# Sigmoids from tanh, attention steps in another order, and softmax sums inverted during the recurrence, in a hybrid attention and RWKV-7 encoder layer

## The edit

- The sigmoids of the preparation become `tanh` of half the argument. With T the tanh, sigmoid = (1 + T) / 2; the halves go into later steps: the decay constant is halved, the scan adds 1 at each step, `kfac` takes halved parameters from a new tile `halves`, and `kka` becomes (T + 1) * kk, moved from GpSimd to VectorE, with its half in `xb`. The gate's sigmoid becomes a tanh and a copy.
- `values` moves from the end of the maxima into the shifts of group 0; the preparation is spread over fewer steps, so that it ends ahead of `row` of group 1; fronts and solve start earlier.
- `normal` no longer inverts: VectorE copies the unnormalised heads, ScalarE copies one row of sums into the tile `ring`, and SP stores it in DRAM. In the recurrence GpSimd's queue loads all sums as 128x16, VectorE inverts them (in round pair 3), the inverses go to DRAM and come back broadcast, and GpSimd multiplies `branches` by them.

```diff
-    C = DECAY_SCALE
+    C = DECAY_SCALE / 2
...
-        def sigmoids(tile, base, off):
+        def tanhs(tile, base, off):
             for b in range(parts):
                 ins = act.activation(tile[:, b * TB:(b + 1) * TB], PR[:, off + b * TB:off + (b + 1) * TB],
-                                     ACT.Sigmoid, bias=par_of(base + b, p))
+                                     ACT.Tanh, scale=0.5, bias=half_of(base + b, p))
...
-                ins = dve.tensor_tensor_scan(cum_s[:, t], ones_s[:, :], sig_s[:, t], 0.0, ALU.mult, ALU.add)
+                ins = dve.tensor_tensor_scan(cum_s[:, t], ones_s[:, :], sig_s[:, t], 0.0, ALU.add, ALU.add)
...
-            pool_prep.done(pool.tensor_tensor(both(al_s), both(al_s), over(kk_s), ALU.mult), u, "kka")
...
-            done(dve.tensor_tensor(sig_s[:, 0:w], cum_s[:, 0:w], sig_s[:, 0:w], ALU.subtract), "before")
+            done(dve.scalar_tensor_tensor(out=sig_s[:, 0:w], in0=cum_s[:, 0:w], scalar=-1.0, in1=sig_s[:, 0:w],
+                                          op0=ALU.add, op1=ALU.subtract), "before")
+        if piece == 8:
+            done(dve.scalar_tensor_tensor(out=each(al_s), in0=each(al_s), scalar=1.0, in1=both(kk_s), op0=ALU.add, op1=ALU.mult), "kka")
...
             act_did("eb")
-            pool_did("kka")
-            done(dve.tensor_tensor(out("b"), each(al_s), each(eb_s), ALU.mult), "xb")
+            mine("kka")
+            pool_did("kdir")
+            done(dve.scalar_tensor_tensor(out=out("b"), in0=each(al_s), scalar=0.5, in1=each(eb_s),
+                                          op0=ALU.mult, op1=ALU.mult), "xb")
...
+                dve.tensor_scalar(const.halves[:, :, :], const.par[:, :, :], 0.5, None, ALU.mult).then_inc(const.halved, 1)
...
-        ATTEND += [("max", 0, t) for t in range(NT)] + [("values", i) for i in range(NT // 2)] + [("row", 0)]
-        ATTEND += [("shift", 0, kt) for kt in range(NT)] + [("parts", 1)]
+        ATTEND += [("max", 0, t) for t in range(NT)] + [("row", 0)]
+        for kt in range(NT):
+            ATTEND.append(("shift", 0, kt))
+            if 1 <= kt <= NT // 2:
+                ATTEND.append(("values", kt - 1))
+        ATTEND.append(("parts", 1))
...
-        NORMED, PREPARED = ATTEND.index(("parts", 0)), ATTEND.index(("shift", 1, NT - 4))
+        NORMED, PREPARED = ATTEND.index(("parts", 0)), ATTEND.index(("row", 1))
         FRONTS, SENDS = Begin.FRONTS, Begin.SENDS
-        BEGIN = {("shift", 1, NT - 3): FRONTS[0] + SENDS[0] + FRONTS[1] + SENDS[1], ("shift", 1, NT - 1): FRONTS[2],
-                 ("sum", 1, 0, 0): FRONTS[3], ("sum", 1, 0, 1): Begin.SOLVE}
+        BEGIN = {("shift", 1, 1): FRONTS[0] + SENDS[0], ("shift", 1, 2): FRONTS[1] + SENDS[1], ("shift", 1, 4): FRONTS[2],
+                 ("shift", 1, 5): FRONTS[3], ("shift", 1, NT - 1): Begin.SOLVE}
...
+                def attend(what, u, *i):
+                    if what == "normal" and i[0] == NG - 1:
+                        sp.wait_ge(den_ready, (u + 1) * NG)
+                        sp.dma_start(const.den[u * GH:(u + 1) * GH, :].rearrange("h n -> (h n)").unsqueeze(0), k_att[den_row(u), :])\
+                            .then_inc(const.den_out, 16)
...
-                            act.activation(gd_s[:, :], gd_s[:, :], ACT.Sigmoid).then_inc(lora_ready, 1)
+                            act.activation(gd_s[:, :], gd_s[:, :], ACT.Tanh, scale=0.5).then_inc(gate_tanh, 1)
+                            act.wait_ge(gate_tanh, 1)
+                            act.activation(gd_s[:, :], gd_s[:, :], ACT.Copy, scale=0.5, bias=0.5).then_inc(lora_ready, 1)
...
+                    if what == "normal":
+                        g = i[0]
+                        act.wait_ge(summed, u * NG + g + 1)
+                        q = den_row(u)
+                        act.activation(k_att[q, g * TG:(g + 1) * TG], bank(third, g)[q, :], ACT.Copy).then_inc(den_ready, 1)
...
-                        dve.reciprocal(rec, bank(third, g)[HD:P, :]).then_inc(norm_step, 1)
...
-                            ins = dve.tensor_tensor(br_s[h % 2 * HD:h % 2 * HD + HD, h // 2, :], bank(third, g)[0:HD, cols],
-                                                    rec[:, cols], ALU.mult)
-                        ins.then_inc(norm_step, 1)
+                            ins = dve.tensor_copy(br_s[h % 2 * HD:h % 2 * HD + HD, h // 2, :], bank(third, g)[0:HD, cols])
+                        ins.then_inc(copied, 1)
...
+                    def invert(r):
+                        if r == 4:
+                            pool.wait_ge(const.den_out, 16 * GROUPS)
+                            pool.dma_start(den_s[:, :], by_row(const.den)).then_inc(den_in, 16)
+                        if r == 8:
+                            pool.wait_ge(den_inverted, 1)
+                            pool.dma_start(by_row(const.rec), den_s[:, :]).then_inc(rec_out, 16)
+                        if r == 10:
+                            pool.wait_ge(rec_out, 16)
+                            for h in range(2):
+                                pool.dma_start(rec_s[half(h), :, :], const.rec.rearrange("(a q) n -> q a n", q=2)[h].unsqueeze(0)
+                                               .broadcast_to([HD, KW, TB])).then_inc(rec_in, 16)
+                        if r == 14:
+                            pool.wait_ge(rec_in, 32)
+                            attended = const.branches[:, 0:KW, :]
+                            pool.tensor_tensor(attended, attended, rec_s, ALU.mult)
...
                     def turn(r, what):
                         if what == "X":
+                            invert(r)
...
+                        if m == 3 and n == 0 and part == "T":
+                            dve.wait_ge(den_in, 16)
+                            dve.reciprocal(den_s[:, :], den_s[:, :]).then_inc(den_inverted, 1)
```

More of the change, by code:

```diff
@@ L156, in __init__ @@
         self.rkh, self.ka1 = a.sb("rkh", [P, PAIRS]), a.sb("ka1", [P, PAIRS])
+        self.halves, self.halved = a.sb("halves", [P, NPAR, PAIRS]), a.ctx.enter_context(a.nc.semaphore("co_halved"))
         self.u_stored = [a.ctx.enter_context(a.nc.semaphore(f"co_u_stored{i}")) for i in range(2)]
+        self.den, self.rec = (a.nc.dram_tensor(m, [HEADS, TB], F32, kind="Internal").ap() for m in ("den", "rec"))
+        self.den_out = a.ctx.enter_context(a.nc.semaphore("co_den_out"))
         self.rstd_own = a.nc.dram_tensor("rstd_own", [P, TB], F32, kind="Internal").ap()
@@ L210, in preparation @@
     dve_prep = Steps(sem("dve_prep"), units(
-        ["kkraw", "cum", "mid", "end", "clamp", "invert", "spread", "kk", "kfac", "centre", "before", "xa", "xb", "xk"],
-        ["kkraw", "cum", "mid", "end", "clamp", "invert", "spread", "kk", "kfac", "centre", "before", "kb", "rb",
+        ["kkraw", "cum", "mid", "end", "clamp", "invert", "spread", "kk", "kfac", "centre", "before", "kka", "xa", "xb", "xk"],
+        ["kkraw", "cum", "mid", "end", "clamp", "invert", "spread", "kk", "kfac", "centre", "before", "kka", "kb", "rb",
          "xr", "xa", "xb", "xk", "bonus"]))
@@ L216, in preparation @@
         ["sig", "al", "square", "norm", "g", "vt", "er", "ea", "eb"]))
-    pool_prep = Steps(sem("pool_prep"), units(["kdir", "kka"], ["kdir", "kka"]))
+    pool_prep = Steps(sem("pool_prep"), units(["kdir"], ["kdir"]))
     pe_prep = Steps(sem("pe_prep"), units(["xw", "xa", "sumsq", "turnn", "turnv"],
                                           ["xw", "xa", "sumsq", "xg", "turnn", "turnv", "sumrb"]))
-    par_of = lambda n, p: par_s[:, n, p:p + 1]
+    par_of, half_of = (lambda n, p: par_s[:, n, p:p + 1]), (lambda n, p: const.halves[:, n, p:p + 1])
     def load(sp, u, tile, block, loaded):
@@ L280, in act_piece @@
             pe_did("xw")
-            done(sigmoids(sig_s, W0 if OWN else W0_PRE, 0), "sig")
+            if u == 0 and not OWN:
+                act.wait_ge(const.halved, 1)
+            done(tanhs(sig_s, W0 if OWN else W0_PRE, 0), "sig")
         if piece == 1:
@@ L287, in act_piece @@
             pe_did("xa")
-            done(sigmoids(al_s, A0 if OWN else A0_PRE, 2 * TB if OWN else 0), "al")
+            done(tanhs(al_s, A0 if OWN else A0_PRE, 2 * TB if OWN else 0), "al")
         if piece == 2:
@@ L637, in project @@
         u_ps = [a.ps(f"u_ps{i}") for i in range(BANKS)]
+        const.branches = br_s
         ones_in, const_in, par_ready = sem("ones_in"), sem("const_in"), sem("par_ready")
@@ L864, in _ @@
                 dve.tensor_scalar(const.rkh[:, :], const.par[:, R_K, :], 0.5, None, ALU.mult)
-                dve.tensor_scalar(const.ka1[:, :], const.par[:, K_A, :], -1.0, 1.0, ALU.mult, ALU.add).then_inc(par_ready, 1)
+                dve.tensor_scalar(const.halves[:, :, :], const.par[:, :, :], 0.5, None, ALU.mult).then_inc(const.halved, 1)
+                dve.tensor_scalar(const.ka1[:, :], const.par[:, K_A, :], -0.5, 1.0, ALU.mult, ALU.add).then_inc(par_ready, 1)
                 dve.wait_ge(par_ready, 1)
@@ L1028, in _ @@
                 begin.load(sp)
```

(8 more changed lines are left out.)

16 lines of the change are left out of this document (7 added, 9 removed).

## The program it belongs to

```python
u = rms_norm(x, ln_mix_pre) @ w_in
attn = axial_gqa_attention(q, k, v)             # 8 heads in 2 groups: softmax(q k / 8) v
z = centred_shift_mix(u[..., OFF_R:OFF_GATE], shift_mu)
w_log = -softplus(-(w0 + tanh(wd) @ w_up)) - 0.5
decay = exp(-exp(w_log))                        # = exp(-exp(-0.5) * sigmoid(w0 + ...))
a = sigmoid(a0 + ad @ a_up)                     # per direction
g = sigmoid(gd) @ g_up
kk = normalised(k * k_k)
k_dir = k * (1.0 + (a - 1.0) * k_a)
y = scan(r, decay, k_dir, v, -kk, kk * a)       # forwards and backwards
rw = (norm(y) + bonus) * g
merged = gate0 * (attn @ w_branch0) + gate1 * (rw @ w_branch1)
x = x + rms_norm(merged @ w_out)                # and then the feed-forward part
```

## The kernel as it stood

| | us |
|---|---|
| median of 3 runs | 1014.49 (1014.41 to 1016.67) |
| the profiled execution, its own time | 1014.58 |
| its span, core 4, the slowest | 1012.8 |
| spans of the 8 cores | 998.5 to 1012.8 |
| TensorE busy | 884.6 (87%) |
| VectorE busy | 637.7 (63%) |
| ScalarE busy | 395.4 (39%) |
| GpSimd busy | 127.1 (13%) |

### Profiler output for the unedited kernel

How to read it: one execution, slowest core, us unless ns; L and a number is a source line. 1 busy time by engine, 2 the same in 40 slices (tenths; PEclk the granted TensorE clock), 3 DMA queues, 4 the chain that set the end, 5 groups by cost and what they waited for, 6 DMA issues and landing times. The chain is left out here.

```text
span 1012.8 us, 16773 instructions; the slowest of 8 cores (998.5 to 1012.8 us)
## 1 busy us (share of the span) xinstructions
PE 884.6 (87%) x6646; PEld 810.5 (80%) x6646; DVE 637.7 (63%) x1379; ACT 395.4 (39%) x732; POOL 127.1 (13%) x98
## 2 busy tenths in 40 slices
PE   5999989989367859589999989998999799999995
PEld 4899979979134435479888888897999799999995
DVE  5733584767566684675667786633768686666444
ACT  4423352544337242123333322323654454444441
POOL 4311040232511010001000000000000200000001
PEclk9999897999659989798999999995999899999998
DMA  6514241431500000111111111301556445555551
GB/s 156 147 40 167 80 138 51 137 129 43 149 27 29 28 1 25 45 29 30 30 29 30 30 29 30 119 20 38 188 170 187 125 150 185 188 186 174 196 172 42
DMA packets 59893, 95.44 MB, mean 94 GB/s; under 512 B 26788, under 2 KB 37604, under 8 KB 59688
## 3 DMA queue, kind: packets, MB, share of 16 engines
q1 hardware_dynamic: 59656, 93.85, 30.4%
q0 software_dynamic: 160, 0.52, 0.2%
HBM read 81.12 MB, written 12.45 MB: 92 GB/s over the span
## 5 line engine op out<-in xcount | busy, mean ns | idle before, releaser
L87 PE MATMUL fi_b<-fi_h_hi,fi_whi 128*128 128x256 f32 x480 | 140.1, 292 | 9.1 <-DVE fi_h_lo L2037 9.1
L87 PE MATMUL pr_u_ps<-pr_h_hi,pr_whi 128*128 128x258 f32 x456 | 138.1, 303 | 4.0 <-DVE pr_wlo L822 2.2
L87 PE MATMUL fi_b<-fi_h_hi,fi_wlo 128*128 128x256 f32 x480 | 138.4, 288 | 0.0
L87 PE MATMUL fi_b<-fi_h_lo,fi_whi 128*128 128x256 f32 x480 | 138.2, 288 | 0.0
L87 PE MATMUL pr_u_ps<-pr_h_lo,pr_whi 128*128 128x258 f32 x456 | 133.0, 292 | 0.0
L87 PE MATMUL pr_u_ps<-pr_h_hi,pr_wlo 128*128 128x258 f32 x456 | 132.8, 291 | 0.0
L2027 DVE TENSOR_TENSOR fi_wlo<-spare,fi_whi 128x1024 fp32r<-128x1024 f32 (+1 forms) x100 | 119.3, 1197 | 12.9 <-ACT fi_whi L1931 9.8
L1931 ACT ACTIVATE fi_whi<-spare 128x1024 fp32r<-128x1024 f32 (+1 forms) x100 | 103.2, 1034 | 27.7 <-PE fi_b L87 22.9
L87 PEld LDWEIGHTS fi_b<-fi_h_hi,fi_whi 128*128 128x128 f32 x480 | 94.6, 197 | 10.4 <-issue 5.9
L87 PEld LDWEIGHTS pr_u_ps<-pr_h_hi,pr_whi 128*128 128x128 f32 x456 | 91.0, 200 | 6.8 <-DVE pr_wlo L822 2.5
L87 PEld LDWEIGHTS fi_b<-fi_h_hi,fi_wlo 128*128 128x128 f32 x480 | 94.9, 198 | 0.0
(11 more groups left out here) (324 smaller groups left out, 2009.0 us busy)
## 6 DMA issues: line engine op xcount, KB each, us to landing
spare<-w_rest SPq DMA_DIRECT2D x92, 512.0 KB, 4.4
pr_w<-w_in SPq DMA_DIRECT2D x21, 512.0 KB, 4.5
uT<-branches SPq DMA_DIRECT2D x9, 512.0 KB, 2.9
pp_work<-xT SPq DMA_DIRECT2D x16, 258.0 KB, 4.2
blocks_a<-rf_abk SPq DMA_DIRECT2D x12, 256.0 KB, 2.4
spare<-w_rest SPq DMA_DIRECT2D x8, 384.0 KB, 3.7
blocks_a<-rw_abk SPq DMA_DIRECT2D x8, 256.0 KB, 2.4
pp_up<-up_pre SPq DMA_DIRECT2D x4, 384.0 KB, 5.1
```

Of the source, the lines that this page charges most:

```text
L87: mm = pe.matmul(out, w[a](k), x[b](k), start=start and k == 0 and part == 0, stop=stop and k == kt - 1 and part == 2)
```

## A guess before measuring

TensorE bounds projection, recurrence and last stage; in the shared stage the order of handing work between engines does. 10.6 us (shared stage) + 1.3 (projection) = 11.9 off 1014.58 gave 1002.7 us, range 991 to 1012.

## Timing with the edit

Faster: a run takes 1.7% less time than it did.

The changed kernel takes 998.55 us (median of 4 runs, 997.87 to 1000.29) where the kernel before took 1014.49 on the same chip (median of three runs, 1014.41 to 1016.67): ratio 0.983, 95% interval 0.980 to 0.986, some 16 us. A fourth run of the kernel before fell into a slower state of the chip (1074.57 us) and is not compared. The profiled execution took 1000.29 us; its cores span 983.7 to 998.5 us, 990.9 on their mean, against 1006.4 before. The forecast was 1002.7 us, so the gain is about 4 us larger than the 11.9 forecast.

A forecast was written before the change was run, and what follows sets the result against it.

The forecast's parts named there:

- The stage: Shared stage, core 4: TensorE resumes in the recurrence at 402.7 instead of 413.35, 10.6 us gained.
- The shifts of group 0: Attention shifts in the shared stage, carrying preparation and value turns: 30.5 us, low bound 23.5.
- the way to row 0: Shared stage up to the end of group 0's row products: forecast at 295.8 us, before 303.30.
- the way from row to row: Shared stage, group 0's row products to group 1's: forecast 71.7 us, the latter ending near 367.
- The projection: Projection: removing the load at 222.04, ahead of sigmoids for which TensorE waited 3.4 us, gains 1.3 us.
- The recurrence at nothing: Recurrence: GpSimd's transfers and product and the small inversion cost nothing; 3 us if a `Z` comes late once.
- No wait on `Z` of GpSimd: Sign expected in the changed profile: TensorE does not wait for GpSimd's `Z` in the recurrence.
- The rival of the Trainium skill: Table loads: a switch costs some 2.66 us in total, 4.1 us more gained, 998.6 us; chance 0.01.
- The chains that add: Shared stage: preparation waits stop attention too, +27.5, 1030.2 us; signs include group 1's row after 376; chance 0.04.
- units that keep their pace: Shared stage: preparation units keep 27.5 us each, 1012.7 us, no change; chance 0.12.
- hidden loads: Table loads: neither wait shrinks, as ScalarE is late for another reason, +3.9, 1006.6 us; chance 0.09.
- chains that hide each other better: Shared stage: shifts take 7.0 us less and maxima 4.0 less, 991.7 us; chance 0.10.

The follow-up runs named there:

- five kernels with sigmoids: The kernel before, and it with only the reordering, only the deferred inversion, both, or only kka moved to VectorE; the four variants' ratios 0.998, 0.993, 0.999, 0.999.
- nine with tanh: All kernels whose sigmoids are made from tanh: the changed kernel, its repeat and variants, and the kernel before with tanh alone or with one other part; ratios 0.979 to 0.994.
- no_inversion: Changed kernel still storing the sums, without loading, inverting, spreading or multiplying them in the recurrence; mean span -18.6 us against the kernel before, ratio 0.980.
- r_alone: Kernel before with only the reordering, sigmoids and in-stage inversions kept; 39 table loads, mean span -0.1 us, ratio 0.998.
- kka_on_vectore: Kernel before with only the product kka moved from GpSimd to VectorE, sigmoids kept; mean span -3.2 us, ratio 0.999.

## Looking back

### Why the prediction came out as it did

- **The stage: right, and its parts nearly so.** On core 4 the forecast had 29.7 us to row 0, 71.7 to row 1, 19.3 to the sums, 14.3 and 1.6; measured are 31.7, 69.6, 18.6, 13.9 and 1.4. The shifts of group 0 took 28.8 us in place of 30.5. So the sum is 1.4 us better than forecast, with some luck: the way to row 0 was 2.0 us too short, in part because the row products took 3.57 us and not the 2.78 of the earlier trace rows, and the way from row to row 2.1 too long. On the mean of the cores the stage gained 13.9 us in place of 10.6: core 4 was one of those with the shortest way from row to row before (56.9 us, others up to 61.1, with the second row's products at 3.5 us in place of the 1.91 of the earlier trace rows), and in the changed kernel the cores lie closer together (68.1 to 70.3). Taking one core for all was worth about 2 us.
- **The projection: the term that was mis-sized.** The step said that the load at 222.04 stands ahead of the wait of 3.4 us, and priced it at its length, 1.3 us, with nothing for `kka`. The five kernels with sigmoids end the projection at 261.2 on their mean, the nine with tanh at 258.2: 3.0 us. The step left out what the wait did to the clock behind it and what GpSimd's product did to VectorE ahead of it.
- **The recurrence at nothing: right**, shown by no_inversion. "No wait on `Z` of GpSimd" was missed by 0.8 us: TensorE, now back 1.4 us behind the last sum and not 6.4, waits so long for the first `Z` (0.3 us before). It waits as long in no_inversion, so the deferred work isn't the cause.
- **The price of a load.** The rival of the Trainium skill, page "ScalarE: Activation LUTs", section "What ACT_TABLE_LOAD costs", a drain of 1.38 us beside the load itself, gave 998.6 us, which is what was measured. The trace speaks against it all the same. In r_alone a function ends at 296.46, the load runs from 296.47 and the next function begins at 297.76; that is 1.30 us for a whole switch. Nine more loads, with GpSimd's product, make the way between the rows 13.1 us longer, at most 1.45 each. By that section nine switches would come to some 24 us, an estimate from its 2.66 us each. The number agreed by chance.
- **What the argument did not see.** It priced the three parts as a sum. They are not one: the order needs tanh, and the order and the deferral share a gain. The sum came out since all three were there.
- The chains that add, units that keep their pace, hidden loads, chains that hide each other better: none came. The row of group 1 was over at 360.6, 101.3 us into the stage; 376 on the forecast's time line is 109.9. The shifts of group 0 took 28.8 us, not the 23.5 of their low bound.

### What to carry to other kernels

Before reordering work of two kinds on ScalarE, look at their tables: an order that interleaves them is worth what its table loads leave of it (here -7.5 us of the stage without them, +2.9 with them), and a function from the same table (tanh for a sigmoid, its halves folded into later steps) is what opens the order. A load matters where an engine waits behind it and not by count: the seven that tanh removed, with a product off GpSimd, gave 6 us, and fourteen more gave nothing. Price a wait of TensorE by its length and by the clock behind it, and average marks over all cores before trusting a term of 2 us.

### What the hardware showed beyond expectation

- TensorE's clock falls behind one wait of a few us in an otherwise full stretch: behind 3.37 us without a product it ran its products at 1.2 GHz from 219.87 to 225.18 us on core 1, and so on five of eight cores, not on three with the same wait. Behind 2.6 us (kka_on_vectore) it fell on five of eight too; behind the 1.2 us of the nine kernels with tanh it fell on none.
- The sixteen row products took 1.91 us where the clock was full and 3.57 where it was half, and on some cores a time between the two; behind the wait of 3.5 us for the join of group 1 it was half on all eight cores of the changed kernel.
- The inversion of 64x512 numbers takes 3.36 us and that of 128x16 0.25; one of 128x256, as many numbers as 64x512, takes 1.75 (the last stage of either kernel). What counts in these rows is the length of the row and not how many partitions it fills. A copy of two 64x256 takes 0.85.
